# Hybrid attention and delta-rule block: who steps the threshold search of ScalarE, and who transposes the solved blocks

## What was changed

ScalarE keeps only the count of each of its probes (now signalled by `probed`). The comparison with the goal and the next trial are two VectorE instructions, "update", placed at slot a1 for the probe at f0, at f3 for the one at f3, and at f5 for the one at m2; ScalarE's next probe waits for `updated`. The transposed copy `solT` is made by GpSimd directly behind its solution instead of by ScalarE at s1. One constant tile is gone.

```diff
@@ -857,6 +857,7 @@
 HEAD_STEP = NB16 * BLOCK_STEP
 
 PROBE_AT = {"act": ("f0", "f3", "m2"), "dve": ("a0", "m1", "f4")}
+UPDATE_AT = {"f0": "a1", "f3": "f3", "m2": "f5"}
 CLOSE_AT = ("a0", "m1", "f4")
 FAR = 1.0e30
 
@@ -907,6 +908,11 @@
             free = [slot for slot in range(STAGES // 2, self.slots) if slot % STAGES in map(at, places)]
             for k in range(BITS):
                 self.put(eng, free[k], "probe", o, BITS - 1 - k)
+                if eng == "act":
+                    here = free[k] % STAGES
+                    later = at(UPDATE_AT[ROUND[here]]) - here
+                    self.put("dve", free[k] + later, "update", o, BITS - 1 - k)
+                    last = free[k] + later
             last = max(last, free[BITS - 1])
 
         free = [slot for slot in range(last + 1, self.slots) if slot % STAGES in map(at, CLOSE_AT)]
@@ -986,7 +992,7 @@
         junk, act_junk = sb("junk", [P, S], i8), sb("act_junk", [P, S], i8)
         count, bound, sign, value, room = [sb(n, [P, NO]) for n in "count bound sign value room".split()]
         trial, drop = sb("trial", [P, NO], i32), sb("drop", [P, NO], i32)
-        goal, balance, verdict, fell, half_set = [sb(n, [P, 1]) for n in "goal balance verdict fell half_set".split()]
+        goal, balance = [sb(n, [P, 1]) for n in "goal balance".split()]
 
         kv, gb = front_tiles(kept)
         scan = rot[:, :, :, :].rearrange("p a b s -> p (a b s)")
@@ -1016,7 +1022,7 @@
         n_out, sys_in, solved, turned, tri_out, pool_s = map(sem, "n_out sys_in solved turned tri_out pool_s".split())
         rot_in, table_in = [[sem(f"{n}{u}") for u in range(2)] for n in ("rot_in", "table_in")]
         by_cos, by_sin, rotated, rounded, lowered = map(sem, "by_cos by_sin rotated rounded lowered".split())
-        vals_in, begun, probed, selected, sel_s, trial_set = map(sem, "vals_in begun probed selected sel_s trial_set".split())
+        vals_in, begun, probed, updated, selected, sel_s, trial_set = map(sem, "vals_in begun probed updated selected sel_s trial_set".split())
         s_done, masked, max_done, exp_done = [kept[n] for n in "s_done masked max_done exp_done".split()]
         piece_step = sem("piece_step")
         piece = lambda p: (p // 8, p % 8 // 4, p % 4)
@@ -1152,7 +1158,7 @@
         def _(pool):
             st = Steps(pool, pool_s)
             for what, to in ((1.0, ones[:, :]), (EPS, eps_col[:, :]), (float(np.log(QK)), ln_qk[:, :]),
-                             (32768.0, half_set[:, :]), (0.0, single["state"][:, :, :]), (0.0, ring["Y"][:, :, :, :]),
+                             (0.0, single["state"][:, :, :]), (0.0, ring["Y"][:, :, :, :]),
                              (0.0, ring["Dinv"][:, :, :, :])):
                 nc.gpsimd.memset(to, what).then_inc(const_set, 1)
             pool.wait_ge(const_in, 32)
@@ -1183,6 +1189,8 @@
                         st.do(ins)
                     else:
                         ins.then_inc(solved, 1)
+                pool.wait_ge(solved, t + 1)
+                nc.gpsimd.tensor_copy(solT[:, :, :], sol[:, :, :].rearrange("p i j -> p j i")).then_inc(turned, 1)
 
             def steps(t, s):
                 part = {"f": FRONT, "m": MID, "a": TAIL}.get(s[0])
@@ -1216,7 +1224,7 @@
         @block.tensor
         def _(pe_eng):
             eng = pe_eng
-            eng.wait_ge(const_set, 7)
+            eng.wait_ge(const_set, 6)
 
             def heads(name, lhsT, rhs, more=None):
                 for h in range(H):
@@ -1338,28 +1346,17 @@
         @block.scalar
         def _(act):
             nc.scalar.preload_act_table_set("natural_log_exp_and_others")
-            act.wait_ge(const_set, 7)
-
-            turns = Steps(act, probed)
+            act.wait_ge(const_set, 6)
 
             def probe(o, bit):
 
-                N = side.keys_of(o)
-                if bit == BITS - 1:
+                N, turn = side.keys_of(o), BITS - 1 - bit
+                if turn == 0:
                     act.wait_ge(begun, 1)
-                own = trial[:, o:o + 1]
-                turns.do(nc.scalar.activation(act_junk[:, 0:N], score[o][:, 0:N], ACT.Sign, scale=-1.0,
-                                              bias=own.bitcast(fp32), accum_out=balance[:, :]))
-                turns.do(nc.scalar.activation(verdict[:, :], balance[:, :], ACT.Sign, scale=-1.0, bias=goal[:, :]))
-                halves = own.bitcast(u16)
-                half = halves[:, bit // 16:bit // 16 + 1]
-                if bit % 16:
-                    turns.do(nc.scalar.activation(half, verdict[:, :], ACT.Identity, scale=float(2 ** (bit % 16 - 1)), bias=half))
                 else:
-                    turns.do(nc.scalar.activation(fell[:, :], verdict[:, :], ACT.Relu, scale=-1.0))
-                    turns.do(nc.scalar.activation(half, fell[:, :], ACT.Identity, scale=-1.0, bias=half))
-                    if bit:
-                        turns.do(nc.scalar.activation(halves[:, 0:1], fell[:, :], ACT.Identity, scale=0.0, bias=half_set[:, :]))
+                    act.wait_ge(updated, turn)
+                nc.scalar.activation(act_junk[:, 0:N], score[o][:, 0:N], ACT.Sign, scale=-1.0,
+                                     bias=trial[:, o:o + 1].bitcast(fp32), accum_out=balance[:, :]).then_inc(probed, 1)
 
             def extra(slot):
                 for what, n, *bit in side.at("act", slot):
@@ -1418,11 +1415,6 @@
                         last = nc.scalar.activation(T("X", t)[:, h, :], T("X", t)[:, h, :], ACT.Exp, scale=-1.0,
                                                     bias=(gcum if is_own(t) else gln)[:, t, h:h + 1])
                     step(last)
-                if s == "s1":
-                    act.wait_ge(solved, t + 1)
-                    if t:
-                        act.wait_ge(tri_out, 32 * t)
-                    nc.scalar.activation(solT[:, :, :], sol[:, :, :].rearrange("p i j -> p j i"), ACT.Copy).then_inc(turned, 1)
                 if s == "f6" and is_own(t):
                     copy("atT", O("attT", t))
                 if s == "m0":
@@ -1481,9 +1473,14 @@
                     pick.do(nc.vector.tensor_scalar(own(drop), own(count), own(bound), float(2 ** bit), ALU.is_lt, ALU.mult))
                     pick.do(nc.vector.scalar_tensor_tensor(out=own(trial), in0=own(drop), scalar=2 ** bit // 2, in1=own(trial),
                                                            op0=ALU.bitwise_or, op1=ALU.bitwise_xor))
+                elif what == "update":
+                    dve.wait_ge(probed, BITS - bit)
+                    pick.do(nc.vector.tensor_scalar(own(drop), balance[:, :], goal[:, :], float(2 ** bit), ALU.is_ge, ALU.mult))
+                    nc.vector.scalar_tensor_tensor(out=own(trial), in0=own(drop), scalar=2 ** bit // 2, in1=own(trial),
+                                                   op0=ALU.bitwise_or, op1=ALU.bitwise_xor).then_inc(updated, 1)
                 elif what == "fix":
 
-                    dve.wait_ge(probed, 3 * BITS + 3)
+                    dve.wait_ge(updated, BITS)
                     pick.do(nc.vector.tensor_scalar(low, s, own(trial).bitcast(fp32), None, ALU.is_gt, ALU.add, accum_out=own(count)))
                     pick.do(nc.vector.tensor_scalar(own(drop), own(count), own(bound), None, ALU.is_ge))
                     pick.do(nc.vector.tensor_tensor(own(trial), own(trial), own(drop), ALU.add))
```

## The program it belongs to

```python
# sparse attention, per block of 128 queries
iscore = jnp.where(key_pos < limit, iscore, -jnp.inf)
_, sel = lax.top_k(iscore, topk)
...
# delta rule, chunks of 64
m = jnp.where(strict, jnp.einsum('bhncd,bhnsd->bhncs', kb, k) * decay, 0.0)
a = m + jnp.eye(CHUNK)
sol = lax.linalg.triangular_solve(a, rhs, left_side=True, lower=True, unit_diagonal=True)
```

## The kernel as it stood

| | us |
|---|---|
| median of 3 runs (1079.68 to 1143.14) | 1083.87 |
| the profiled execution | 1081.06 |
| span of its slowest core (all cores 1061.2 to 1079.2) | 1079.2 |
| busy: PE 929.5, PEld 812.5, DVE 692.7, ACT 648.9, POOL 474.3 | |
| solves on POOL: first start, last start | 411.4, 706.9 |

### Profiler output for the unedited kernel

How to read it: one execution, slowest core, us unless ns; L and a number is a source line. 1 busy time by engine, 2 the same in 40 slices (tenths; PEclk the granted TensorE clock), 3 DMA queues, 4 the chain that set the end, 5 groups by cost and what they waited for, 6 DMA issues and landing times. The chain is left out here.

```text
span 1079.2 us, 16922 instructions; the slowest of 8 cores (1061.2 to 1079.2 us)
## 1 busy us (share of the span) xinstructions
PE 929.5 (86%) x5905; PEld 812.5 (75%) x5905; DVE 692.7 (64%) x1222; ACT 648.9 (60%) x1202; POOL 474.3 (44%) x645
## 2 busy tenths in 40 slices
PE   5989989999999954867777878887999989999996
PEld 3767768888888842756666767785787879999995
DVE  5667636576655556698987766754898445555553
ACT  6445438677766645788788745543777545554442
POOL 2320347485654425675754577820100124444440
PEclk9989989999999985798999999999999999999999
DMA  6627754664444427766653333120200336555651
GB/s 208 225 83 191 224 161 144 210 179 163 147 135 138 120 80 134 159 151 163 165 145 95 93 85 103 33 56 2 98 1 1 96 120 187 184 189 180 201 194 40
DMA packets 120869, 142.52 MB, mean 132 GB/s; under 512 B 32496, under 2 KB 86352, under 8 KB 120528
## 3 DMA queue, kind: packets, MB, share of 16 engines
q1 hardware_dynamic: 114448, 131.47, 42.9%
q10 hardware_dynamic: 6336, 9.96, 2.6%
HBM read 120.92 MB, written 20.48 MB: 131 GB/s over the span
## 5 line engine op out<-in xcount | busy, mean ns | idle before, releaser
L288 POOL TENSOR_TENSOR wl<-e_front,wh 128x1024 fp32r<-128x1024 f32 x53 | 129.3, 2441 | 203.5 <-ACT wh L608 203.2
L774 PE MATMUL ps<-xh,wh 128*128 128x512 f32 (+1 forms) x480 | 180.9, 377 | 16.7 <-DVE xl L303 11.1
L1712 POOL TENSOR_TENSOR m_wl<-m_raw,m_wh 128x1024 fp32r<-128x1024 f32 x38 | 91.2, 2400 | 213.3 <-ACT m_wh L1861 213.3
L775 PE MATMUL ps<-xl,wh 128*128 128x512 f32 (+1 forms) x480 | 176.9, 369 | 0.0
L776 PE MATMUL ps<-xh,wl 128*128 128x512 f32 (+1 forms) x480 | 176.9, 369 | 0.0
L479 DVE SCALAR_TENSOR_TENSOR conv_out<-ps,cw,conv_out 128x511 f32<-128x511 f32 (+3 forms) x108 | 77.5, 719 | 69.0 <-ACT conv_out L628 66.4
L774 PEld LDWEIGHTS ps<-xh,wh 128*128 128x128 f32 x480 | 92.7, 193 | 38.1 <-issue 15.3
L776 PEld LDWEIGHTS ps<-xh,wl 128*128 128x128 f32 x480 | 92.7, 193 | 15.0
L775 PEld LDWEIGHTS ps<-xl,wh 128*128 128x128 f32 x480 | 93.1, 194 | 14.4 <-issue 0.5
L1801 PE MATMUL m_ps<-m_ah,m_wh 128*128 128x256 f32 x320 | 94.0, 294 | 4.5 <-DVE m_al L2040 3.1
L1861 ACT ACTIVATE m_wh<-m_raw 128x1024 fp32r<-128x1024 f32 x72 | 75.5, 1051 | 35.6 <-DMA m_raw<-w_units 31.6
(11 more groups left out here) (277 smaller groups left out, 2380.2 us busy)
## 6 DMA issues: line engine op xcount, KB each, us to landing
m_raw<-w_units SPq DMA_DIRECT2D x72, 512.0 KB, 3.8
e_front<-w_proj SPq DMA_DIRECT2D x54, 512.0 KB, 4.2
x_raw<-xT SPq DMA_DIRECT2D x32, 512.0 KB, 5.8
projT<-conv_out ACTq DMA_DIRECT2D x32, 256.0 KB, 3.9
e_front<-projT SPq DMA_DIRECT2D x32, 256.0 KB, 5.5
e_front<-gates_dram SPq DMA_DIRECT2D x16, 256.0 KB, 5.3
n_dram<-g_N SPq DMA_DIRECT2D x16, 256.0 KB, 2.3
g_Dinv<-dinv_dram SPq DMA_DIRECT2D x16, 256.0 KB, 2.9
```

The source lines that it names most:

```text
L288: engine.tensor_tensor(wl[:, n % WR], w_raw[:, n % RAW], wh[:, n % WR].bitcast(fp32), ALU.subtract).then_inc(done, 1)
L774: nc.tensor.matmul(acc, high[:, k, :], part(xh), start=(k == 0), stop=False)
L775: nc.tensor.matmul(acc, high[:, k, :], part(xl), start=False, stop=False)
L1712: engine.tensor_tensor(wl[:, n % RING, :], raw[:, n % RAW, :], wh[:, n % RING, :].bitcast(fp32), ALU.subtract).then_inc(done, 1)
```

## Expected

The prediction saw no engine full in the rounds, the limit moving between ScalarE and VectorE; minus 2.7, plus 2.8 and minus 3 us gave minus 2.9 us, 1081 us from 1083.87, range 1071 to 1090 us.

## Timing with the edit

The kernel now needs 0.89% more time.

The changed kernel took 1094.03 us (median of 20 runs, 1086.24 to 1138.31) against 1084.2 us for the kernel before (20 runs beside it). The ratio is 1.0089, 95% interval 1.006 to 1.0118: slower by 0.9%, small but clear, and above the range of the prediction. In some executions of any of these kernels the cores of one die show a lower granted clock and take some per cent longer; the medians hold them, the ratios leave them out.

A forecast was written before the change was run, and what follows sets the result against it.

The forecast's parts named there:

- ScalarE is relieved and its copy of E4 comes sooner, minus 2.7 us; N moves back by about 0.7 us.: In rounds without rotation, E4's copy comes 0.9 us sooner in about three: minus 2.7 us; N about 0.7 us later.
- In rotating rounds VectorE is the limit, and three updates cost plus 2.8 us.: About seven rounds rotating queries and keys: three updates add 1.2 us to VectorE, net plus 0.4 us each, plus 2.8 us.
- GpSimd has slack for 0.7 us more.: GpSimd, which takes over the transposed copy, has room for 0.7 us more; no term in the sum.
- In the last five rounds the copy off ScalarE brings minus 3 us.: In the last five rounds, without a ScalarE probe, E4 is freed by about the copy's 0.63 us: minus 3 us.
- The way to a slower kernel: VectorE stalls at the update ahead of Z2 and N for ScalarE's reading, 1094 us.: At every f3 VectorE waits for ScalarE's reading, Z2 and N behind it; ten probing rounds lose 1 us: 1094 us.

## Review

### Why the prediction was wrong

The measured outcome, 1094.03 us against 1084.2 (ratio 1.0089), has a main cause and a smaller one. The main one is VectorE instructions that are held back by GpSimd. VectorE's step that writes the next trial takes 0.16 us alone; where it met GpSimd's work in a row, the transposed copy, the distance tensor X and a sine step of the rotation, it took up to 4.10 us. Summed over a core the time above 0.16 us rose from 4.8 us to 12.1, and the ten intervals of the middle stage in which the threshold is searched from 195.0 to 201.4 us. With GpSimd's X and sine cut in four pieces and gaps between them, and the change otherwise complete, it was 4.2 us, these intervals took 189.0, and the ratio to the kernel before was 0.9965 (0.9921 to 1.0008). The smaller one lies in the last five intervals, 100.2 us instead of 96.1; the cut left it as it was (99.9).

The steps of the prediction, one by one (E4 is a tile that ScalarE copies from TensorE's result for its next matmul; Z2 and N are tiles that VectorE makes for TensorE):

- *ScalarE is relieved and its copy of E4 comes sooner, minus 2.7 us; N moves back by about 0.7 us.* The mechanism was right: TensorE's wait for ScalarE's E copies fell from 16.6 to 2.3 us (means over the cores). But in the ten probing intervals 10.6 us less of this wait stood against 10.9 us more of the wait for N, 1.1 us a round and not 0.7, so no gain reached the end. With the collisions short, these intervals did fall, from 195.0 to 189.0 us; the kernel before with the same pieces took 194.1. The gain was there, and larger than forecast.
- *In rotating rounds VectorE is the limit, and three updates cost plus 2.8 us.* The updates' own time was sized well (0.21 and 0.16 us each), and with the collisions short the probing intervals show no such loss. The term that failed is what stands in the same queue: the trial step of VectorE's own probe, whose mean of 0.20 us was taken as the price of such a step and as left alone by the change. In the changed kernel its mean on core 7 was 0.58 us. The mean of 0.20, over 448 to 541 us, already held a case of 0.53 us beside GpSimd's solution, and later in the timeline of the same core stood 1.10 and 0.75 us beside a running X of GpSimd; I read past them.
- *GpSimd has slack for 0.7 us more.* This is the step that failed first. GpSimd had the time, and one more copy there in the kernel before took nothing (1.0022, 0.9973 to 1.007). But slack says only that GpSimd's own end isn't late, and nothing on whom its instructions hold up while they run; that term was put at nothing, and the holds rose by 7.3 us a core.
- *In the last five rounds the copy off ScalarE brings minus 3 us.* The sign was wrong: plus 4.1 us. TensorE's wait for ScalarE's E copies did fall there, from 4.7 to 1.0 us. But behind it another wait came to the front, for the solved blocks to land from DRAM (`Y`): 0.0 us before, 5.3 in the changed kernel, 5.8 with the pieces, 3.5 with the copy alone on GpSimd, 0.9 with the updates alone. Most of it is one round, just behind the start of the 13th solution, where every core of the changed kernel shows such a wait, of 3.8 to 5.7 us. On core 0:

```profile
646.65 1.57 SPq L1124 DMA_DIRECT2D g_Y<-y_dram  x1
...
650.66 1.92 PE L1231 MATMUL g_ps<-g_Dinv,g_LT 128*128 128x128 f32 x8 [3.90 <-DMA g_Y<-y_dram]
```

In the kernel before the same matmuls of that round don't wait:

```profile
640.75 0.50 SPq L1118 DMA_DIRECT2D g_Y<-y_dram  x1
...
645.23 1.06 PE L1223 MATMUL g_ps<-g_Dinv,g_LT 128*128 128x128 f32 x8
```

So the prediction took ScalarE's copy for the only thing that E4 waits for there. Why the blocks land too late for TensorE once the copy is GpSimd's is not shown. A collision adds to it on four of the eight cores, with the pass that restores the scores' signs. In the kernel before, core 7, it takes 1.29 us:

```profile
655.60 1.29 DVE L1492 TENSOR_SCALAR e_score<-e_score,g_sign 128x2048 f32<-128x2048 f32 x1
```

In the changed kernel, on the same core, it meets the copy and X of GpSimd and takes twice as long, with Z2 and N behind it:

```profile
661.47 0.61 POOL L1193 COPY g_solT<-g_sol 32x256 f32<-32x256 f32 x1
...
661.81 2.58 DVE L1489 TENSOR_SCALAR e_score<-e_score,g_sign 128x2048 f32<-128x2048 f32 x1
662.05 1.25 POOL L1172 TENSOR_TENSOR g_X<-e_front,e_upper_far 128x512 f32<-128x512 f32 x1
```

It is not what the five rounds lose: with the pieces this pass took 1.29 to 1.34 us on every core, and they were still 99.9 us long.

- *The way to a slower kernel: VectorE stalls at the update ahead of Z2 and N for ScalarE's reading, 1094 us.* The time came out, by another mechanism, and that is luck. VectorE waited for the reading 1.6 us in all on the mean core. It was GpSimd that held it, one instruction earlier.

The Trainium skill describes this coupling, in "SBUF — State Buffer", section "Who interferes with whom": a VectorE instruction with two SBUF inputs contends with a GpSimd instruction that reads SBUF, through a read port that the two share. The trial step has two SBUF inputs, and the comparison ahead of it has one beside its pointer; this case agrees, with 0.16 to 3.72 us for the first on core 7, and 0.21 to 0.22 us for every instance of the second on all cores, also beside a running copy of GpSimd. The same page says, in "Summary: rules for kernel authors", that the one that comes second fully blocks until the first finishes. Here it was held longer: the instruction of 3.72 us outlasted the copy that ran when it began, and two GpSimd instructions that started after it.

About half of the 10.5 us is not idle time at all but TensorE at a lower clock. Between the first and the last solution TensorE stood idle 74.3 us before and 79.5 in the changed kernel, and was busy 216.8 and 222.1 us with the same matmuls (means over the cores). In the ten probing intervals alone idle time rose by 2.0 us and busy time by 4.4. The mean granted clock from 440 to 620 us was 0.946 before, 0.918 in the changed kernel, and 0.954 in it with the collisions short, where TensorE was busy 217.4 us in the rounds and idle 71.5. On core 7 the transposition of N behind its wait took a median of 273 ns a matmul before and 419 ns after; on the other cores the median after was 273 to 330. So the short collisions brought back both parts; in what way the holds lowered the clock was not isolated.

What stays open is why the two halves had to meet. Updates alone gave a stretch of 8.1 us, the copy alone 5.6, both 12.1, more than the sum of the two rises (3.3 + 0.8 over 4.8). Trial steps over 1 us, on all cores, were 20 before, 26 with the updates alone, 22 with the copy alone and 41 with both. The runs show that more of them met GpSimd's unbroken work, and not what brought them there. Each half alone lies between 0.6% faster and 0.4% slower than the kernel before, by the intervals; a loss of 0.3% for the updates alone, which its 3.6 us in the rounds would suggest, isn't excluded.

### What to carry to other kernels

Before work moves to GpSimd, list what VectorE does while it and its neighbours in GpSimd's queue run: the price was paid here by VectorE's instructions that read two SBUF operands, however small, by one long pass with a single one, and by all that stands behind them in order. Look at the largest duration of such a small instruction, not at its mean or median: 160 ns in the median and 1104 at most on core 7 of the kernel before, 3399 on core 6, was the warning. Where the two must overlap, GpSimd work cut in pieces with a completed wait between them lets the other engine in: here the longest trial step fell from 4.10 to 0.72 us at no measurable cost. And where one wait is taken away, look for the one that ended just before it: the copies' wait in the last rounds gave way to a longer one for a transfer, 4.7 us to 5.3.

### What the runs showed of the hardware

- A held VectorE instruction isn't let in between GpSimd instructions that follow each other without a wait. It came through only when GpSimd paused, 0.02 us after the last of them: 3.72 us over a copy, a tensor step of 1.25 us and one of 2.33 us. In the kernel before, core 6, it was 3.40 us over the two tensor steps.
- A wait of GpSimd for the completion of its own last instruction is pause enough, though the next piece starts only about 0.08 us later: trial steps during four pieces of a sine step took 0.46 and 0.52 us.
- It goes the other way too: in the kernel before, core 0, a step of GpSimd's solution over 32x44 elements took 2.14 us beside a 2.22 us VectorE instruction with two SBUF inputs, and 0.26 us for another step of that size.
- The counts of VectorE over 2048 keys took 2.29 to 2.35 us on all cores, with and without GpSimd work beside them; they read one tensor and write an accumulator. The sign pass over the same tensor, without one, went from 1.29 to 2.58 us beside GpSimd's copy and X, but took 1.29 us beside its small solution steps.
- Two changes that each measured 0.998 and 0.999 made 1.009 together: the holds come where instructions of two engines meet that don't wait for each other, and each change moves those (trial steps over 1 us on all cores: 20 before, 22 and 26 with one change, 41 with both).
